# Another order of a few units in a fused decoder layer: transposes, a store, gate units, gate tanh and block masks

### Which function is being tuned?

```python
h = rmsnorm(x, norm1_w[l])
z = h @ w_in[l]
q, k, v, xr, yr, ga, gr = jnp.split(z, split_points, axis=-1)
o_attn = moba_attention(rmsnorm(to_heads(q), q_norm_w[l]), rmsnorm(to_heads(k), k_norm_w[l]), to_heads(v), rel_bias)
xr = causal_depthwise_conv(xr, conv_w[l], conv_b[l])
hr = rg_lru(xr, w_rg_a[l], b_rg_a[l], w_rg_i[l], b_rg_i[l], lru_lambda[l])   # gates, then a scan along the sequence
o_rnn = hr * jax.nn.gelu(yr)
merged = sigmoid(ga + b_gate[l, 0]) * (o_attn @ w_proj_attn[l]) + sigmoid(gr + b_gate[l, 1]) * (o_rnn @ w_proj_rnn[l])
x = x + merged @ w_out[l]
x = x + jnp.square(jax.nn.relu(rmsnorm(x, norm2_w[l]) @ w_ff1[l])) @ w_ff2[l]
```

### What was edited?

Tile 4's transposes come after the v products of tile 1 instead of ahead of those of tile 0. The last store of v is issued ahead of the last stores of q and k. Of chunk 1's gate units, G10 and G11 come before A01 and G16 before A10; for all chunks R of the chunk before comes ahead of A. In the third stage three of four late O units come one W2 unit earlier, the block masks one head earlier, and the tanh of R's gate is queued on ScalarE two matmuls after its first product instead of after the second. The first four O units use three buffers instead of two in turn.

```diff
-    seq = ["G00", "G01", "G02", "A00", "G03", "X04", "G04", "G05", "X05", "X06", "X07", "G06", "G07", "A01", "X10", "G10"]
+    seq = ["G00", "G01", "G02", "A00", "G03", "X04", "G04", "G05", "X05", "X06", "X07", "G06", "G07", "G10", "G11", "A01", "X10", "X11"]
     for s in range(1, NCH):
-        seq += (["R%d5" % (s - 2), "X%d0" % s, "R%d6" % (s - 2), "G%d0" % s, "R%d7" % (s - 2)] if s > 1 else []) + ["X%d1" % s, "G%d1" % s, "X%d2" % s, "G%d2" % s, "X%d3" % s, "G%d3" % s, "G%d4" % s, "G%d5" % s]
-        seq += ["A%d0" % s, "R%d0" % (s - 1), "X%d4" % s, "R%d1" % (s - 1)]
-        seq += ["G%d6" % s, "X%d5" % s, "G%d7" % s, "X%d6" % s, "R%d2" % (s - 1), "X%d7" % s, "R%d3" % (s - 1), "R%d4" % (s - 1)]
-        seq += ["A%d1" % s]
+        if s == 1:
+            seq += ["X12", "G12", "X13", "G13", "G14", "G15", "G16"]
+        else:
+            seq += ["R%d5" % (s - 2), "X%d0" % s, "R%d6" % (s - 2), "G%d0" % s, "R%d7" % (s - 2), "X%d1" % s, "G%d1" % s, "X%d2" % s, "G%d2" % s, "X%d3" % s, "G%d3" % s, "G%d4" % s, "G%d5" % s]
+        seq += ["R%d0" % (s - 1), "A%d0" % s, "X%d4" % s, "R%d1" % (s - 1)]
+        seq += ["X%d5" % s, "G%d7" % s, "X%d6" % s, "R%d2" % (s - 1), "X%d7" % s] if s == 1 else ["G%d6" % s, "X%d5" % s, "G%d7" % s, "X%d6" % s, "R%d2" % (s - 1), "X%d7" % s]
+        seq += ["R%d3" % (s - 1), "R%d4" % (s - 1), "A%d1" % s]
...
-                if nx and dt == 5:
-                    for d2 in range(4, 8):
+                if nx and dt in (4, 5):
+                    for d2 in (range(4, 7) if dt == 4 else (7,)):
                         unit("O", c + 1, d2)
...
-            if c + 1 < NCH and i >= (NH - 2) * (4 * c + 4) + 4:
-                j = i - (NH - 2) * (4 * c + 4) - 4
+            if c + 1 < NCH and i >= (NH - 3) * (4 * c + 4) + 4:
+                j = i - (NH - 3) * (4 * c + 4) - 4
...
+            if kind == "R" and i == 7:
+                later.append((done + 2, ("half", kind, key)))
+                later.sort(key=lambda a: a[0])
...
+        store_v(NCH - 1)
         store_q(NT - 1)
         store_k(NT - 1)
-        store_v(NCH - 1)
...
-        h_tr(4)
         for t in range(4):
             qkv(t, 2)
             qk_tr(t, 1)
+            if t == 1:
+                h_tr(4)
...
-            if t == 0:
-                h_copy(4)
             if t == 1:
                 x_square(5)
+                h_copy(4)
...
-                if dt >= 2:
-                    e.wait_ge(*ev("op_p", c, dt - 2))
+                if dt == 3:
+                    e.wait_ge(*ev("op_p", c, 0))
...
-                e.activation(out=(rs2, rl[0])[dt % 2], in_=bankf[where["O", p[2]]], func=AF.Copy, scale=0.5).then_inc(*up("op_c", c, dt))
-            if p[0] == "end" and p[1] == "R":
+                e.activation(out=(rs2, rl[0], sqt[0], rs2)[dt], in_=bankf[where["O", p[2]]], func=AF.Copy, scale=0.5).then_inc(*up("op_c", c, dt))
+            if p[0] == "half" and p[1] == "R":
                 gate_tanh(*p[2])
...
-                e.tensor_tensor(out=x1T[dt], in0=x1T[dt], in1=(rs2, rl[0])[dt % 2], op=ALU.add).then_inc(*up("op_p", c, dt))
+                e.tensor_tensor(out=x1T[dt], in0=x1T[dt], in1=(rs2, rl[0], sqt[0], rs2)[dt], op=ALU.add).then_inc(*up("op_p", c, dt))
```

### Where does the old version spend its time?

One profiled execution on the slowest core, in us unless ns is written; L12 is line 12 of the kernel. 1 busy time (PEld: TensorE's weight loads), 2 busy tenths in 40 slices (PEclk: granted clock), 3 DMA queues, 4 the chain that ended last, 5 costly groups with the idle time before them and its releaser, 6 DMA issues.

```text
span 2354.6 us, 48475 instructions; the slowest of 8 cores (2340.5 to 2354.6 us)
## 1 busy us (share of the span) xinstructions
PE 2235.0 (95%) x14329; PEld 1103.2 (47%) x14602; DVE 1209.8 (51%) x2123; ACT 1373.7 (58%) x2351; POOL 635.2 (27%) x740
## 2 busy tenths in 40 slices
PE   6999988999999988999999999999999999999999
PEld 2455433444444434455455455555555545544444
DVE  5677588878887874444343344334324332332322
ACT  4566466676767666465655656656666566663111
POOL 4676445544444342011001102002101101111200
PEclk9999999999999999999999999999999999999999
DMA  6787634646454155484655555646556536544543
GB/s 206 198 224 215 126 94 102 142 114 138 100 145 116 54 165 157 133 237 146 177 192 161 151 172 171 187 155 197 159 176 190 164 118 210 162 136 158 193 153 125
DMA packets 191145, 372.12 MB, mean 158 GB/s; under 512 B 14853, under 2 KB 105774, under 8 KB 172464
## 3 DMA queue, kind: packets, MB, share of 16 engines
q1 hardware_dynamic: 183920, 334.92, 45.3%
q0 software_dynamic: 6976, 34.08, 9.1%
HBM read 329.88 MB, written 90.18 MB: 178 GB/s over the span
## 4 chain that ended last, share of the span: by engine, by line
PE 72%; DVE 12%; issue 6%; ACT 4%; DMA 3%; POOL 2%; DVEq 0%; SPq 0%; ACTq 0%; POOLq 0%
PE bank L1109 18%; PE bank L1119 17%; PE bank L997 9%; PE bank L1010 5%; PE bank L766 5%; PE bank L1075 4%; DVE s_cv L1480 4%; PE bank L845 3%; PE bank L893 2%; PE bank L902 2%; DVE s_ii L1568 2%; PE bank L1099 2%; DVE s_rr L1564 2%; DMA s_xs<-x 1%; DVE s_h2T L1664 1%
## 5 line engine op out<-in xcount | busy, mean ns | idle before, releaser
L1337 ACT ACTIVATE s_PT<-bank 128x512 bf16<-128x512 f32 (+1 forms) x1120 | 629.2, 565 | 472.1 <-PE bank L1010 329.6
L1109 PE MATMUL bank<-s_h2T,s_wsl 128*128 128x512 bf16 x1957 | 514.9, 380 | 10.8 <-DVE s_h2T L1664 6.2
L1119 PE MATMUL bank<-s_uT,s_wsl 128*128 128x512 bf16 x1965 | 507.0, 379 | 4.1
L997 PE MATMUL bank<-s_qT,s_kTr 80*128 80x512 bf16 (+1 forms) x1120 | 409.7, 366 | 4.7 <-DMA s_qT<-s_mskT 3.2
L1010 PEld LDWEIGHTS bank<-s_Vr,s_PT 128*128 128x128 bf16 x4144 | 271.0, 97 | 262.1 <-issue 23.2
L1010 PE MATMUL bank<-s_Vr,s_PT 128*128 128x65 bf16 x4144 | 308.8, 193 | 11.2 <-ACT s_PT L1337 10.8
L1899 POOL TENSOR_TENSOR s_uT<-s_rl 128x512 bf16<-128x512 f32 x80 | 83.5, 1044 | 571.7 <-ACT s_rl L1357 571.7
L1109 PEld LDWEIGHTS bank<-s_h2T,s_wsl 128*128 128x128 bf16 x2048 | 168.3, 98 | 136.7 <-issue 9.6
L1694 DVE TENSOR_TENSOR s_uT<-s_rl 128x512 bf16<-128x512 f32 x176 | 126.4, 718 | 204.8 <-ACT s_rl L1357 204.6
L1119 PEld LDWEIGHTS bank<-s_uT,s_wsl 128*128 128x128 bf16 x2048 | 168.1, 98 | 133.1 <-issue 3.3
L1357 ACT ACTIVATE s_rl<-bank 128x512 f32<-128x512 f32 x256 | 152.4, 596 | 131.6 <-PE bank L1109 130.6
(11 more groups left out here) (177 smaller groups left out, 2832.4 us busy)
## 6 DMA issues: line engine op xcount, KB each, us to landing
s_wsl<-wff_s SPq DMA_DIRECT2D x128, 1024.0 KB, 5.9
s_xs<-x SPq DMA_DIRECT2D x32, 512.0 KB, 8.4
t_s<-s_t SPq DMA_DIRECT2D x64, 256.0 KB, 4.3
wff_s<-wff_p POOLq DMA_DIRECT2D x16, 1024.0 KB, 14.4
s_t1r<-t_s SPq DMA_DIRECT2D x56, 256.0 KB, 3.9
s_rmr<-rm_s SPq DMA_DIRECT2D x56, 256.0 KB, 4.6
rm_s<-s_t SPq DMA_DIRECT2D x48, 256.0 KB, 2.4
s_x1T<-xT SPq DMA_DIRECT2D x44, 256.0 KB, 5.6
```

Of the source, the lines that this page charges most:

```text
L997: e.matmul(out=bankf[b][:, 0:CH - q0], lhsT=kTr[gi % 2][0:80, o:o + 128], rhs=qT[c % 2][0:80, h, q0:CH], start=True, stop=True).then_inc(* ...
L1109: m = e.matmul(out=bankf[b], lhsT=wsl[sl % 4].rearrange("p (a b) -> p a b", a=8)[:, i, (f % 4) * 128:(f % 4 + 1) * 128], rhs=h2T[:, i, :], ...
L1119: m = e.matmul(out=bankf[b], lhsT=wsl[sl % 4].rearrange("p (a b c) -> p a b c", a=2, b=16)[:, dt % 2, i, :], rhs=uT[:, i, :], start=(i == ...
L1337: e.activation(out=PT[ns % 6][:, 0:CH - q0], in_=bankf[where["S", c, h, kt]][:, 0:CH - q0], func=AF.Exp).then_inc(*up("ex", c, h, kt))
```

### What were the times without the change?

| what | value |
|---|---|
| median of 3 runs | 2356.11 us (lowest 2355.19) |
| the profiled execution's own time | 2356.2 us |
| its span on the slowest core | 2354.6 us |
| TensorE (PE) busy | 2235.0 us, 95% |
| ScalarE (ACT) busy | 1373.7 us, 58% |
| VectorE (DVE) busy | 1209.8 us, 51% |
| GpSimd (POOL) busy | 635.2 us, 27% |
| chain that ended last: PE, DVE, issue, ACT, DMA | 72%, 12%, 6%, 4%, 3% |
| mean granted TensorE clock of the core | 0.988 |

### What did the forecast say?

TensorE, busy 95% of the span, was taken to set the time, so only its gaps and the clock loss around them could be won back. Gains of 11, 3, 8 and 2 us sum to 24 of 2356: 2332 us, range 2314 to 2350.

### Faster or slower?

The edit cost 0.84% of the run time.

The changed kernel takes 2373.94 us (median of 6 runs), the kernel before 2356.2 us: a ratio of 1.0084, with a 95% interval of 1.0054 to 1.0113. It is slower, by 17.7 us.

What follows compares the result with a forecast made beforehand.

Steps and rivals of the forecast that it cites:

- a shorter wait of TensorE for h2T: Third stage: three output units one W2 unit earlier shorten the wait for h2T, 6.2 us over six chunks; 2 us gain.
- The first recurrent chunks: 310 to 330 and 350 to 370 us: v stored some 10 us earlier, gate units fill TensorE; 11 of 19.8 us.
- The start: 40 to 60 us: tile 4's transposes no longer hold up two v products, normalisation chain stays as long; 3 us gain.
- The start of the mixed stage: Earlier tanh, third evacuation buffer and earlier masks remove most of 5.0 and 3.2 us waits, part of clock loss; 8 us.
- The strongest way to no gain: First recurrent chunks: VectorE and DMA queues set their end, three back-to-back convolutions delay scans, gaps return one unit later; about 2354 us.

### Why was the prediction wrong?

The forecast was 2332 us, within 2314 to 2350; the changed kernel took 2373.94 us, against 2356.2. Two stretches of it lost 33.0 us and two gained 16.7 us (medians of eight cores). Nearly all of the loss comes from two of its moves. With both undone and all else changed, cores 4 to 7 took 2325.7 to 2337.3 us, where the same cores took 2342.0 to 2352.4 in the kernel before; their median is 32.8 us under the changed kernel's. Some 4 us of the loss, in the second stage, stayed even so, and what causes them is open.

- **Main cause, the three output projection units (O) moved ahead of the fifth W2 unit at the end of each chunk: 17 of the 19.3 us lost in the third stage, where 2 us of gain were forecast.** The step took the move as a shorter wait of TensorE for h2T, the normalised input of the MLP, and put what the O units need beside their matmuls at nothing. Each needs a residual tile from HBM. The three units had covered the load of the fourth unit's tile, which goes out only behind the fifth W2 unit. Without that cover VectorE waits up to 6.1 us for it (core 1), ScalarE's square waits for VectorE, the attention's exponentials stand behind the square, and TensorE waits for them up to 3.0 us and loses clock besides. With the O units alone put back the third stage, from the second half of chunk 0 on, took 1337.4 us, against 1354.5 changed and 1335.2 before; with this move alone made in the kernel before it took 1352.1 us. With the loads issued one W2 unit earlier and the O units still early, a half chunk in which no O unit waited for a load took 114.4 us, as long as before. The wait for h2T stayed the same: 5.8 us on core 1 of both kernels. The other 2 us of the 19.3 were not traced.
- **Second cause, the first recurrent unit (R) ahead of the first gate group (A) in every chunk: 12 to 14 us lost, where the prediction had no term.** It counted the new order only at the first chunks, where the trace showed gaps. From chunk 2 to the third stage the changed kernel lost 13.7 us. The swap removes six waits of A for its inputs (9.0 us in all on core 3), but decay, root and scan are placed relative to A and come later against the X units. A GELU waits for the product at their end (scan times an earlier GELU), and TensorE waits for the bank of that GELU six times, 16.0 us in all on core 1. Made alone, from chunk 2 on, in the kernel before, the swap lengthened this stretch from 457.5 to 469.4 us; undone in the changed kernel, the stretch took 458.9 to 467.1 us on cores 0 to 3, against 469.8 to 476.0 on the same cores with it, and the second stage ended 14.4 us earlier.
- **The first recurrent chunks, 11 us of gain forecast from an earlier store of v and three gate units moved ahead:** mis-sized, and then lost. The store did go out 13.8 us and land 22 us earlier on core 1, but the first decay began only some 3 us earlier than the faster first stage alone would make it (8.4 us in all), because ScalarE's own queue now stood before it. With A ahead of R and all else changed, chunk 2 began at 392.0 us on cores 0 to 3 (median) instead of 402.1: 10.1 us, of which the first stage gave 5.4, so some 5 us were won here. With R ahead of A, TensorE waited 7.9 us for the scan's product at the first R unit (core 1), instead of 3.6 us, and chunk 2 began at 396.8 us.
- **The start, 3 us forecast:** 5.4 us measured at the end of the first stage (265.5 and 260.1 us). TensorE's waits for normalised tiles fell from 16.9 to 11.5 us (core 1), by more than the step counted.
- **The start of the mixed stage, 8 us forecast:** 11.9 us measured (153.4 to 141.5 us). The mechanism held: the waits of 5.0 us for the gate tanh and 3.2 us for the masks are gone, and the clock from 900 to 920 us is 1.00 instead of 0.83. No run separates the three moves made there.

The strongest way to no gain that the prediction named was that three convolutions back to back delay the scans and the gaps of the first recurrent chunks come back one unit later (2354 us). A gap did come back at the first R unit, but the swap of R and A had the larger part in it: with A ahead of R and the convolutions still back to back, the wait there was 3.6 us instead of 7.9. It explains none of the 33 us, which lie behind the start of chunk 2.

### What carries over to other kernels?

Before a unit is moved, list everything it consumes, its loads and the buffers these need included, and ask whose cover it was: a unit that starts earlier can uncover the load of the one that stays. On an engine with one queue for several chains, a wait of a side chain becomes a wait of the main one, so the wait to look for is not at the moved work but behind it. In a list whose items are placed relative to each other, a swap of two neighbours shifts all that hangs on them, in every chunk, also where the trace showed no gap to win.

### What did the runs show that had not been expected?

A half chunk with a single new wait of 3.0 us at its end (chunk 2, core 1) became 6.0 us longer (116.7 against 110.7): the granted clock from 1500 to 1520 us was 0.83, so the wait cost about twice its length. The start of the mixed stage became not only shorter but the same on all cores: 141.4 to 141.5 us over eight cores, where the kernel before took 149.9 to 154.3 us.
